# No drain of GpSimd's queue between stages, and expert slots moved to the stages' ends and heads

**Profile.** One profiled execution on the slowest core, in us unless ns is written; L12 is line 12 of the kernel. 1 busy time (PEld: TensorE's weight loads), 2 busy tenths in 40 slices (PEclk: granted clock), 3 DMA queues, 4 the chain that ended last, 5 costly groups with the idle time before them and its releaser, 6 DMA issues. The chain is left out here.

```text
span 3848.4 us, 30261 instructions
## 1 busy us (share of the span) xinstructions
PE 2857.7 (74%) x9486; PEld 1603.9 (42%) x9486; DVE 2471.6 (64%) x5235; ACT 927.3 (24%) x2189; POOL 1009.0 (26%) x746
## 2 busy tenths in 40 slices
PE   6749378525962794445399508699999999999998
PEld 5436344323531442322154306545555555555554
DVE  2231746774859666877267589766666666676666
ACT  1220111632311114611132115411112111121111
POOL 0000024122420342235233100033333333333332
PEclk9769689667986897766699758899999999999999
DMA  6234299556970896546689405499999999999996
GB/s 215 74 112 142 72 380 379 178 198 245 405 299 18 344 371 223 206 178 212 231 332 376 145 14 204 173 408 405 396 390 398 405 414 394 397 399 395 399 403 252
DMA packets 249838, 1075.90 MB, mean 280 GB/s; under 512 B 25336, under 2 KB 87800, under 8 KB 162240
## 3 DMA queue, kind: packets, MB, share of 16 engines
q0 software_dynamic: 99872, 704.82, 46.7%
q1 hardware_dynamic: 149808, 369.17, 25.5%
HBM read 1008.35 MB, written 65.55 MB: 279 GB/s over the span
## 5 line engine op out<-in xcount | busy, mean ns | idle before, releaser
L1565 POOL DMA_INDIRECT arena<-in_experts,arena x640 | 918.1, 1434 | 2020.6 <-DVE arena L1608 2001.8
L1608 DVE SCALAR_TENSOR_TENSOR arena<-arena 128x1024 f32<-128x1024 f32 x640 | 819.1, 1280 | 103.9 <-ACT arena L1586 103.7
L1644 DVE CUSTOM_DVE_ANT_0 arena<-arena 128x1024 f32<-128x1024 f32 x640 | 780.6, 1220 | 74.7 <-DMA arena<-in_experts,arena 61.7
L2206 PE MATMUL d_s_ps<-arena 128*128 128x384 f32 x2048 | 686.9, 487 | 22.2 <-DMA arena<-in_ut 22.2
L2215 PE MATMUL d_acc<-arena 128*128 128x512 f32 x1536 | 679.4, 592 | 0.0
L2206 PEld LDWEIGHTS d_s_ps<-arena 128*128 128x128 f32 x2048 | 386.9, 189 | 328.0 <-issue 80.1
L2215 PEld LDWEIGHTS d_acc<-arena 128*128 128x128 f32 x1536 | 291.2, 190 | 341.3 <-issue 307.2
L1584 ACT ACTIVATE arena<-arena 128x1 f32<-128x1 f32 x640 | 129.2, 202 | 971.0 <-DVE arena L1644 970.4
L2259 DVE TENSOR_TENSOR arena<-arena 128x384 f32<-128x384 f32 x128 | 71.7, 560 | 443.9 <-ACT arena L2237 431.6
L1586 ACT ACTIVATE arena<-arena 128x1 f32<-128x1 f32 x640 | 188.4, 294 | 20.7
L2237 ACT ACTIVATE arena<-d_s_ps 128x384 f32<-128x384 f32 x128 | 63.0, 492 | 441.1 <-PE d_s_ps L2206 441.1
(11 more groups left out here) (446 smaller groups left out, 3290.3 us busy)
## 6 DMA issues: line engine op xcount, KB each, us to landing
arena<-in_ut SPq DMA_DIRECT2D x128, 512.0 KB, 13.0
arena<-in_vd SPq DMA_DIRECT2D x128, 512.0 KB, 10.2
arena<-in_w_t SPq DMA_DIRECT2D x96, 512.0 KB, 8.0
wd_scratch<-arena SPq DMA_DIRECT2D x12, 2048.0 KB, 7.0
arena<-wd_scratch SPq DMA_DIRECT2D x16, 1536.0 KB, 29.4
arena<-in_w_n SPq DMA_DIRECT2D x9, 2048.0 KB, 7.8
arena<-in_w_out SPq DMA_DIRECT2D x24, 512.0 KB, 8.4
arena<-in_w_query SPq DMA_DIRECT2D x24, 512.0 KB, 3.5
```

The source lines that it names most:

```text
L1565: pool.indirect_dma_start(out=c["ring"][:, s0 % RING, :], out_offset=None, in_=self.io["experts"], in_offset=bass.IndirectOffsetOnAxis(ap= ...
L1608: dve.scalar_tensor_tensor(out=h, in0=c["ring"][:, r, D:2 * D], scalar=c["coef"][:, r:r + 1], in1=h, op0=ALU.mult, op1=ALU.add).then_inc(s ...
L1644: dve.tensor_tensor_reduce(out=u, in0=u, in1=self.entry(i)["n2"], scale=1.0, scalar=0.0, op0=ALU.mult, op1=ALU.add, accum_out=c["dots"][:, ...
L2206: last = nc.tensor.matmul(s_ps[j % 2][:, 0:DN], us[j % NU][:, k, :], n2t[:, :, k, :], start=(k == 0), stop=(k == KD - 1))
```

**Starting point.**

| what | value |
|---|---|
| median of three runs | 3852.43 us |
| profiled execution: time, span | 3850.09 us, 3848.4 us |
| TensorE busy, share of span | 2857.7 us, 74% |
| VectorE busy | 2471.6 us, 64% |
| ScalarE busy | 927.3 us, 24% |
| GpSimd busy | 1009.0 us, 26% |
| mean DMA rate | 280 GB/s |
| stages of group b | about 595 to 1263 us |
| stages of group c | about 1263 to 2304 us |
| spread | about 2304 to 2493 us |
| dense | about 2493 to 3848 us |

**Computes.**

```python
n = rmsnorm(x)                                  # combined projection of n: q, k, v, recurrence inputs, gates
oa = diff_attention(q, k, v)                    # 4 heads, two softmax maps; sampled tokens read a paged cache
ob = hgrn2(q_b, f, i)                           # gated linear recurrence with a 128 x 128 state for each of 4 heads
h = x + (sig(ga) * (oa @ wa) + sig(gb) * (ob @ wb)) @ w_out
q = (rmsnorm(h) @ w_query)                      # routing: 8 heads, product keys, the best 16 experts of each
idx, w = topk_product_keys(q, sub_keys)         # 8 * 16 = 128 expert slots of each token, of 16384 experts
a = gelu(einsum('td,thkd->thk', rmsnorm(h), expert_u[idx]))
y = rmsnorm(h + einsum('thk,thkd->td', w * a, expert_v[idx]))
```

**Change tried.** Every stage's block is opened with `no_gpsimd_drain=True`, so that its end no longer holds GpSimd until its DMA queue is empty. A stage's share of slots is split in a head (run at its beginning), a middle (spread as before) and a tail (run at its end). 17 slots move from dense into earlier stages. In attend_sample the slots between the sampled tokens go to one place behind the value weights, and the state products are put between the cached values.

```diff
+HEAD, TAIL = (0, 1), (2, 1)
...
-        block = st.enter_context(nc.Block())
+        block = st.enter_context(nc.Block(no_gpsimd_drain=True))
...
     def stage(self, build, g):
-        share, self.open, self.last = SHARES[g.name, build]
+        share, self.open, self.last, self.head, self.tail = SHARES[g.name, build]
...
     def due(self, done, total):
-        if self.last and done == total:
+        if self.last and done >= total:
             return self.end
-        return self.begun + self.share * done // total
+        if done > total:
+            return self.given
+        return self.begun + self.head + (self.share - self.head - self.tail) * done // total
...
# attend_sample, gpsimd
-                side.pool(n, 2 * NS)
-            side.pool(1, 1)
+            side.pool(*TAIL)
# attend_sample, tensor: moved behind the weights
-            pe.wait_ge(qz_ready, NS)
-            pe.wait_ge(new_ready, NS)
-            for h in range(H):
-                for b in range(NS):
-                    last = nc.tensor.matmul(so_ps[:, h, :], q_z[:, h, b, :], s0[:, b, h, :],
-                                            start=(b == 0), stop=(b == NS - 1))
-            last.then_inc(so_done, 1)
...
                 last.then_inc(v_used, 1)
+                if b == NRING - 1:
+                    states()
# attend_sample, vector
-                side.dve(b + 1, 2 * NS)
...
+            side.dve(1, 1)
             dve.wait_ge(so_done, 1)
             link(v.tensor_copy(o_all[0:NS, len(g.tiles) - 1], so_ps[:]))
-            side.dve(1, 1)
...
+            side.dve(*TAIL)
# the other stages: at the beginning of scalar and vector, and at the end of scalar, vector and gpsimd
+            side.dve(*HEAD)
...
+            side.dve(*TAIL)
...
-SHARES = {("b_", project): (46, 2, False), ("b_", attend_prompt): (14, 2, False), ("b_", hgrn): (12, 2, False),
-          ("b_", hgrn_out): (4, 2, False), ("b_", merge): (54, 2, False), ("b_", route): (0, 2, False),
-          ("c_", project): (58, 5, False), ("c_", attend_prompt): (20, 5, False),
-          ("c_", attend_sample): (12, 5, False), ("c_", hgrn): (12, 5, False), ("c_", hgrn_out): (6, 5, False),
-          ("c_", merge): (54, 5, False), ("c_", route): (0, 5, False), ("c_", spread): (0, 5, False),
-          ("c_", dense): (640, 5, True)}
+SHARES = {("b_", project): (46, 2, False, 0, 0), ("b_", attend_prompt): (14, 2, False, 0, 2),
+          ("b_", hgrn): (13, 2, False, 0, 3), ("b_", hgrn_out): (6, 2, False, 3, 2),
+          ("b_", merge): (54, 2, False, 0, 0), ("b_", route): (5, 2, False, 4, 1),
+          ("c_", project): (58, 5, False, 0, 0), ("c_", attend_prompt): (20, 5, False, 0, 2),
+          ("c_", hgrn): (13, 5, False, 0, 3), ("c_", attend_sample): (12, 5, False, 0, 2),
+          ("c_", hgrn_out): (7, 5, False, 3, 2), ("c_", merge): (54, 5, False, 0, 0),
+          ("c_", route): (5, 5, False, 4, 1), ("c_", spread): (2, 5, False, 0, 2),
+          ("c_", dense): (640, 5, True, 6, 0)}
```

More of the change, by code:

```diff
@@ L456, in _ @@
                 side.act(N_COLS + n + 1, total)
+            side.act(*TAIL)
         @block.vector
         def _(dve):
-            side.dve(1, 1)
+            side.dve(*TAIL)
         @block.gpsimd
         def _(pool):
-            side.pool(1, 1)
+            side.pool(*TAIL)
         @block.tensor
@@ L621, in post @@
                                      scale=c["subln"][:, 0:1]).then_inc(oat_stored, 1)
+            side.act(*HEAD)
             exps(0)
@@ L1045, in _, with states @@
                     ).then_inc(row_landed[r], 16)
-                side.pool(n, 2 * NS)
-            side.pool(1, 1)
+            side.pool(*TAIL)
         @block.tensor
         def _(pe):
+            def states():
+                pe.wait_ge(qz_ready, NS)
+                pe.wait_ge(new_ready, NS)
+                for h in range(H):
+                    for b in range(NS):
+                        last = nc.tensor.matmul(so_ps[:, h, :], q_z[:, h, b, :], s0[:, b, h, :],
+                                                start=(b == 0), stop=(b == NS - 1))
+                last.then_inc(so_done, 1)
             for b in range(NS):
@@ L1110, in _ @@
                 nc.scalar.copy(v_sb[:], v_ps[:]).then_inc(v_copied, 1)
-                side.act(b + 1, 2 * NS)
+                if b == 0:
+                    side.act(*HEAD)
             act.wait_ge(neg_ready, 1)
@@ L1237, in _ @@
         def _(pool):
-            side.pool(1, 1)
+            side.pool(*TAIL)
         @block.scalar
         def _(act):
+            side.act(*HEAD)
             act.wait_ge(gate_landed, 16 * (1 + g.sampled))
             nc.scalar.activation(flat(gate), flat(gate), ACT.Silu).then_inc(silu_done, 1)
-            side.act(1, 2)
             act.wait_ge(ms_ready, 1)
@@ L1260, in _ @@
                 v.memset(gate[:, NG - 1], 0.0).then_inc(tail_clear, 1)
-            side.dve(1, 2)
+            side.dve(*HEAD)
             link(v.tensor_tensor(flat(squares), flat(o_all), flat(o_all), ALU.mult))
@@ L1440, in _ @@
             turned(*tiles[NG - 1])
-            side.act(steps, steps)
+            side.act(*TAIL)
         @block.vector
@@ L1474, in _ @@
                                        in1=norm2[0:R, :], op0=ALU.mult, op1=ALU.mult).then_inc(n2_ready, 1)
-            side.dve(steps, steps)
+            side.dve(*TAIL)
         @block.gpsimd
         def _(pool):
-            side.pool(1, 1)
+            side.pool(*TAIL)
 class Nothing:
@@ L1512, in __init__ @@
         self.at = {"dve": 0, "act": 0, "pool": 0}
-        self.begun = self.given = self.share = self.open = 0
+        self.begun = self.given = self.share = self.open = self.head = self.tail = 0
         self.asked = self.stored = 0
@@ L1523, in stage @@
         self.share = self.given - self.begun
+        assert self.head + self.tail <= self.share or self.last
     def due(self, done, total):
-        if self.last and done == total:
+        if self.last and done >= total:
             return self.end
-        return self.begun + self.share * done // total
+        if done > total:
+            return self.given
+        return self.begun + self.head + (self.share - self.head - self.tail) * done // total
     def where(self, b):
@@ L1569, in pool @@
         self.at["pool"] = max(self.at["pool"], to)
-        if self.last and done == total and not self.closed["pool"]:
+        if self.last and done >= total and not self.closed["pool"]:
             self.closed["pool"] = True
@@ L2075, in _ @@
             nc.scalar.activation(sm[:, 1:2], sm[:, 1:2], ACT.Sqrt).then_inc(rms_ready, 1)
+            side.act(*TAIL)
         @block.gpsimd
         def _(pool):
+            side.pool(*HEAD)
             pool.wait_ge(idx_ready, 1)
```

**Outcome.** The edit hardly moved the run time (-0.36%).

The changed kernel takes 3841.99 us (median; 3828.86 to 3846.62), the kernel before, timed beside it, 3853.85 us: a ratio of 0.9964, with a 95% interval of 0.9956 to 0.9973. It is faster by 0.36%, some 12 us, and not by 72.

What follows compares the result with a forecast made beforehand. The prediction took TensorE to bound the dense last third, and stages in series with GpSimd's queue draining at boundaries to limit what lies ahead. Terms: 50 + 20 + 10 - 8 = 72 us gained, so 3780 us, range 3750 to 3825.

Steps and rivals of the forecast that it cites:

- 50 us from the missing drain: Stage boundaries: about 10 us each for two projections and two merges, 5 us each for two recurrences, nothing elsewhere.
- 20 from the sampled attention: Sampled attention: 12 us from six slots leaving the VectorE-bound loop, 6 to 8 us from moving the state products.
- 10 from dense: Start of the dense experts: fewer gathers may shorten the starved beginning by some 10 us.
- less 8 for the moved slots: Stage edges: added tail and head slots mostly run under stores and loads waited for anyway; charged 8 us.
- that half of the argument: Dense experts, bound by TensorE: 17 slots of 2.5 us of VectorE leaving the stage buy little by themselves.
- the 1248 us of the forecast: Dense experts, last third of the kernel: TensorE busy 1232.74 of 1248 us at full clock, DMA engines 0.98.
- 5 us to be gained in each: Recurrences of groups b and c: the missing drain saves about 5 us in each.
- shorter by 12 us: Sampled attention's loop over tokens, taken as VectorE-bound: six slots leave it, saving 12 us.
- The way to the other side: Remaining barrier waits for gathers; 17 edge slots lie bare, weight loads slowed by gathers: 3870 us, chance of slower 0.04.

**Why the prediction was wrong.**

The prediction was 3780 us: 50 us from the missing drain, 20 from the sampled attention, 10 from dense, less 8 for the moved slots. The kernel took 3842 us. The step that failed is the one that let the added tail and head slots "mostly run under stores and loads that are waited for anyway", with a price of 8 us; they cost about 50.

- **The main cause: the moved slots give back most of what the rest gains.** With the drain left out and the sampled attention reordered, but every other slot where it was, the kernel took 3789.7 us; the heads, tails and 17 moved slots raise that to 3842 us, by 52 us. The price looked at VectorE's time alone, and it counted the 17 slots that left dense; but 40 slots stand in a head or a tail of the changed kernel, against 7 in the one of 3789.7 us. And each slot that VectorE finishes lets GpSimd send off another gather of 1 MB, which at a stage's edge is under way just when the next stage's first loads, or this stage's last stores, must land. Those waits were not idle time to be filled; they were waits for the same DMA engines. One gather sent off by routing's tail, 1.5 us ahead of the projection of c, put that stage's first product at 15.5 us after its start; with no slots in routing it came after 10.0 us. At the end of group b's output stage of the recurrence, the wait for the last store was 9.5 us with the tail's gathers and 2.9 us without.
- **Dense: 10 us to be gained became 16 us lost.** I had argued that fewer gathers shorten its starved beginning. The head of six slots starts gathers at once: TensorE's first sums came 49.2 us after the stage began (before: 26.4 us), with the DMA engines at 1.01 of their time. With this head at 0 the first sums came after 30.1 us, dense fell from 1370.9 to 1358.3 us, and the kernel took 3825 us. Further on TensorE is busy for 300.00 of every 300 us in either kernel, whatever VectorE is given (the 15 us that it lacked in the 1248 us of the forecast are the end of the kernel), so the slots that left dense bought nothing; that half of the argument held. The Trainium skill, page "DMA: Bandwidth & Descriptors", section "Queues, rings and completion order", has each DMA engine take turns, packet by packet, between the queues that have work. By that rule the gathers' queue and the queue of SyncE's loads slow each other, and the trace agrees as far as the wait goes: the first expert matrix was used 18.1 us after the stage's start instead of 8.4 us. The turns themselves no run here shows.
- **The recurrence: 5 us to be gained in each became 2 lost.** Without the drain alone these stages fell from 78.0 and 78.0 us to 70.2 and 71.7. With the moved slots they took 79.8 and 80.4. Moving the recurrence's own tail back into its loop changed little (78.6 and 79.0 us). The attention's tail ahead of it delayed the first loads, so that the gates were ready 14.0 us after the start instead of 8.0 in group b, and 14.3 instead of 8.4 in group c; one more slot in each took 2.35 us.
- **The drain: mechanism right, size 50 us against 38.7.** Left out alone, it brought the kernel from 3850.3 to 3811.7 us. The boundaries gained some 61 us (the merges 11.7 and 15.7, the projections 6.3 and 13.4, the recurrences 7.8 and 6.3), more than I had put down. What I had left out is that gathers which no longer have to land before the boundary slow the first loads behind it: routing took 5.1 and 4.5 us more (its first weights were used 8.4 us after they were asked for, in place of 3.5), the output stage of b 3.8.
- **The sampled attention: the size near, in part by luck, and one half of the reason wrong.** I expected 20 us; added to the missing drain, the new order gave the kernel 22, but the stage itself only 12.8, and 5.6 us of the rest lie ahead of it, where its order changes nothing. The loop over the tokens did not get shorter by 12 us (six slots, which at the forecast's own 2.5 us would be 15): a token's step takes 10.6 us in either kernel, since it is a chain of two broadcasts on TensorE, a copy on ScalarE and VectorE's work, and the slots had run in VectorE's gap. The gain came behind the loop: from its end to the use of the weighted values it takes 46.9 us instead of 57.5. Of this, 6.0 us were gained ahead of the weights' products, where the state products had stood, as forecast. The other 4.5 lie among the products with cached values, where GpSimd no longer mixes expert gathers into those of the cached values; that this is the reason was not tested by itself.
- **The way to the other side** that I named had two parts. Weight loads slowed by gathers in flight is what happened, and I had given it too little weight. That the barrier would still wait for the gathers did not happen: from merge to routing, the last gather and the next stage are 1.7 us apart, before 15.5. With the drain put back under the moved slots the kernel took 3908.6 us, so the moved slots cost more with the drain than without it.

**What to carry to other kernels.**

Work put into an engine's gap at a stage's edge has to be priced by what it triggers, here a gather of 1 MB a slot, and not by the engine's idle time alone: if the gap is a wait for a load or a store, a transfer started there can make the gap longer. When several parts are changed at once, measure each alone: here two parts gave 62 us together and the third took 52 of that back. Taking slots off VectorE in dense bought nothing, as TensorE was that stage's limit.

**What the runs showed of the hardware.**

- With the drain the end of a stage holds about as long as the gathers in flight need to land (median 10.6 us from issue to landing): 15.5 us from the issue of the last of several gathers in a row to the next stage at one boundary. With `no_gpsimd_drain=True` it is 1.7 us.
- An issue itself can be held for long beside gathers: the first `in_vd` of dense, 512 KB, took SyncE 21.11 us to issue in the changed kernel, with six gathers going out beside it, 6.79 us without dense's head and 2.32 us in the kernel before; everything behind it in SyncE's order waited as well. The DMA engines were about as busy each time (1.01, 1.02 and 0.97 of the first 26.6 us), so that share alone does not tell it.
